# S5 blocks inside the SSD of a hybrid layer: separate buffers, earlier stores and loads, another order on ScalarE

## The diff under test

- The phase table E of an S5 block has two buffers; the block's second product writes over its own table (T3 is gone).
- v has a buffer of its own name, V, which lies over the first bytes of Yb; U of a block is free when its sy job is evacuated. The next Yb waits for the v store.
- sbu comes a step earlier, sy four steps behind it in all blocks; gelu runs at the head or the end of a step by the position in the group.
- The diagonal matrices of groups 1 to 3 are made by GpSimd ahead of the u stage, stored in DRAM and loaded at step 13 of each group.
- The stores of b, u and the K tables are issued earlier by SyncE, the loads of the first S5 blocks behind them; Tz is cleared and filled at steps 2 and 3.
- The second difference matrix and the second exponential of a step move behind the late matmuls and the state copy.
- v is loaded into other buffers at step 61, the glu jobs run at steps 64 to 67, and two of the four loads of om go behind the loads of x.

```diff
@@ -236,7 +237,8 @@
     assert cv.off == 80896
-    kbuf = [Carver(o_).get([128, 4, 128], BF16) for o_ in (51200, 52224, 108480, 25600, 26624, 27648, 103808, 104832)]
+    kbuf = [Carver(o_).get([128, 4, 128], BF16) for o_ in (80896, 31712, 108480, 25600, 26624, 27648, 103808, 104832)]
+    stg = [Carver(51200 + 1024 * k).get([128, 4, 128], BF16) for k in range(3)]
     cv = Carver(69632, 81920)
@@ -246,11 +248,12 @@
     cv = Carver(84928, 94144)
-    T1, T2, T3 = [cv.get([128, 2, 256], F32) for _ in range(3)]
-    E = cv.get([128, 2, 256], F32)
+    T1, T2 = [cv.get([128, 2, 256], F32) for _ in range(2)]
+    E = [cv.get([128, 2, 256], F32) for _ in range(2)]
     fin = [cv.get([128, 16, 16], F32)]
...
     Yb = cv.get([128, 2, 272], F32)
+    V = Carver(97216).get([128, 2, 272], BF16)
     U = [cv.get([128, 2, NB], BF16) for _ in range(2)]
@@ -280,8 +283,8 @@
     sgl = [cv.get([128, 512], F32) for _ in range(2)]
-    vch = hflat[:, 4 * NT:4 * NT + 8192].rearrange("p (k j b) -> p k j b", k=4, j=8)
-    vsm = hflat[:, 4 * NT + 8192:8 * NT].rearrange("p (k j b) -> p k j b", k=4, j=4)
+    vch = [Carver(o_).get([128, 8, 256], BF16) for o_ in (84928, 89024, 97216, 101312)]
+    vsm = Carver(93120, 94144).get([128, 4, 4, 16], BF16)
 
@@ -537,10 +540,17 @@
     def s5_in(i):
-        return 3 + 7 * i // 2
+        return 2 + 7 * i // 2
 
     def s5_out(i):
-        return s5_in(i) + (3 if i % 2 else 4)
+        return s5_in(i) + 4
+
+    def gelu_at(i):
+        K = s5_out(i) + 1
+        s = K % 17
+        if s and (s - 1) % 4 == 1:
+            return K + 1, 0
+        return K, 1 if s and (s - 1) % 4 == 3 else 0
 
@@ -579,9 +589,8 @@
                 add_jobs((K_, 3), ("sbu", 0, 0, i_))
-        if K_ >= 66 and K_ < 70:
-            n0_, n1_ = ((0, 4), (4, 8), (8, 14), (14, 20))[K_ - 66]
-            add_jobs((K_, 3), *[("glu", 0, n_ // 4, n_ % 4) for n_ in range(n0_, n1_)])
+        if 64 <= K_ < 68:
+            add_jobs((K_, 3), *[("glu", 0, n_ // 4, n_ % 4) for n_ in range(5 * (K_ - 64), 5 * (K_ - 63))])
         if K_ < NK_ and s_:
@@ -744,7 +753,11 @@
             sp.dma_start(out=esc[:, d0:d0 + n], in_=EB[r:r + 24, c0:c0 + n]).then_inc(sem("dst"), 16)
+        sp.wait_ge(sem("bblk"), 4)
+        sp.dma_start(out=b_scr, in_=Bblk).then_inc(sem("bst"), 16)
         for scr, t, last in ((asc, PA, "PA2"), (vsc, PV, "PV2")):
+            if last == "PV2":
+                u_out_sp()
             sp.wait_ge(sem("d_act"), D_ACT[last])
@@ -766,10 +779,22 @@
 
-    def diag_pool(g, ccs):
+    def diag_pool(ccs):
         for cc in ccs:
             for k in range(4):
-                pool.tensor_scalar(out=diag[:, cc, k, :], in0=ident, scalar1=cwb[:, g, cc, k:k + 1], scalar2=None, op0=ALU.mult).then_inc(sem("diag"), 1)
+                pool.tensor_scalar(out=diag[:, cc, k, :], in0=ident, scalar1=cwb[:, 0, cc, k:k + 1], scalar2=None, op0=ALU.mult).then_inc(sem("diag"), 1)
+
+    def diag_scr_pool():
+        pool.wait_ge(sem("c_id"), 32)
+        for n in range(15):
+            g, cc = 1 + n // 5, n % 5
+            for k in range(4):
+                i = pool.tensor_scalar(out=stg[n % 3][:, k, :], in0=ident, scalar1=cwb[:, g, cc, k:k + 1], scalar2=None, op0=ALU.mult)
+            i.then_inc(sem("dgw"), 1)
+            pool.wait_ge(sem("dgw"), n + 1)
+            if n:
+                pool.wait_ge(sem("dgst"), 16 * n)
+            pool.dma_start(out=dg_scr[g - 1, :, cc], in_=stg[n % 3].rearrange("p a b -> p (a b)")).then_inc(sem("dgst"), 16)
 
@@ -802,22 +827,21 @@
         if i >= 2:
-            sp.wait_ge(sem("v_out"), 32 * (i - 1))
-            wait_full(sp, "sy", 0, 1, i - 2)
+            wait_evac(sp, "sy", 0, 1, i - 2)
         for q in range(2):
...
     def load_e_sp(i):
-        if i:
-            sp.wait_ge(sem("rem"), i)
-        sp.dma_start(out=E, in_=e_scr[:, i]).then_inc(sem("el"), 16)
+        if i >= 2:
+            sp.wait_ge(sem("hist"), i - 1)
+        sp.dma_start(out=E[i % 2], in_=e_scr[:, i]).then_inc(sem("el%d" % (i % 2)), 16)
 
...
         for q in range(2):
-            sp.dma_start(out=v_scr[:, 2 * i + q], in_=U[i % 2][:, q, 0:272]).then_inc(sem("v_out"), 16)
+            sp.dma_start(out=v_scr[:, 2 * i + q], in_=V[:, q]).then_inc(sem("v_out"), 16)
 
@@ -825,41 +849,60 @@
         for i in range(16):
-            if K == s5_out(i) + 2:
+            if K == gelu_at(i)[0] + 1:
                 store_v_sp(i)
-        for i in range(1, 16):
-            if K == s5_in(i) - 1 and i >= 2:
+        for i in range(2, 16):
+            if K == s5_out(i - 2) + 1:
                 load_u_sp(i)
-            if K == s5_in(i):
+            if K == s5_out(i - 2):
                 load_e_sp(i)
-        if K == 61:
+        if K == 3:
+            sp.wait_ge(sem("pz"), 2)
+            sp.wait_ge(sem("kst"), 128)
+            for j in range(8):
+                sp.dma_start(out=Tz[16 * j:16 * j + 16, :, 16 * j:128], in_=kt_scr[:, :, 0:128 - 16 * j]).then_inc(sem("tz"), 16)
+        if K == 60:
             sp.wait_ge(sem("fin"), 16)
...
-        if K == 62:
+        if K == 61:
...
             sp.wait_ge(sem("v_out"), 512)
+            wait_evac(sp, "sy", 0, 1, 15)
+            for kt in range(4):
+                sp.dma_start(out=vch[kt], in_=v_scr[:, 8 * kt:8 * kt + 8, :, 0:256].rearrange("j g c b -> (g c) j b")).then_inc(sem("v_in"), 16)
+            for kt in range(4):
+                sp.dma_start(out=vsm[:, kt], in_=v_scr[0:4, 8 * kt:8 * kt + 8, :, 256:272].rearrange("j g c b -> (g c) j b")).then_inc(sem("v_in"), 16)
             sp.wait_ge(sem("omst"), 192)
-            for t in range(4):
+            for t in range(2):
                 sp.dma_start(out=om[t][:, 0:9, :], in_=om_scr[:, t]).then_inc(sem("omin%d" % t), 16)
-        if K == 64:
-            wait_full(sp, "z", 3, 4, 2)
-            for kt in range(4):
-                sp.dma_start(out=vch[:, kt], in_=v_scr[:, 8 * kt:8 * kt + 8, :, 0:256].rearrange("j g c b -> (g c) j b")).then_inc(sem("v_in"), 16)
-                sp.dma_start(out=vsm[:, kt], in_=v_scr[0:4, 8 * kt:8 * kt + 8, :, 256:272].rearrange("j g c b -> (g c) j b")).then_inc(sem("v_in"), 16)
 
...
         load_rl_sp(0)
+        for b in range(8):
+            sp.wait_ge(sem("ktab"), b + 1)
+            g0 = 8 * (b // 2) + b % 2
+            sp.dma_start(out=kt_scr[:, g0:g0 + 7:2, :], in_=kbuf[b][0:16]).then_inc(sem("kst"), 16)
         sp.wait_ge(sem("xspill"), 144)
+        load_er_sp(0)
+        load_hs_sp(0)
+        load_rl_sp(1)
+        load_hs_sp(1)
+        sp.wait_ge(sem("u_out"), 64)
+        sp.wait_ge(sem("bst"), 16)
+        sp.wait_ge(sem("es"), 128)
+        load_u_sp(0)
+        load_e_sp(0)
+        load_u_sp(1)
+        load_e_sp(1)
         for q in range(2):
             sp.dma_start(out=E2s[64 * q:64 * q + 64], in_=esc.rearrange("(a q) t -> q a t", q=2)[q:q + 1, :, TP:NT].to_broadcast([64, 12, 64])).then_inc(sem("e2"), 16)
-        load_er_sp(0)
-        load_rl_sp(1)
-        load_hs_sp(0)
-        load_hs_sp(1)
+        sp.wait_ge(sem("kst"), 128)
+        sp.dma_start(out=st0, in_=s5s0_d).then_inc(sem("c_st0"), 16)
+        sp.dma_start(out=s5v, in_=s5v_d).then_inc(sem("c_st0"), 16)
 
@@ -874,14 +917,17 @@
                         load_er_sp(rho + 1)
-                if s == 0 and g:
-                    load_rl_sp(tau + 1)
+                if s == 15 and g < 3:
+                    load_rl_sp(tau + 2)
             if K and (K - 1) % 17:
...
                     load_hs_sp(B + 2)
+            if s == 13 and g < 3:
+                wait_full(sp, "conv", g, 4, 4)
+                sp.dma_start(out=diag.rearrange("p a b c -> p a (b c)"), in_=dg_scr[g]).then_inc(sem("dgl"), 16)
             if s == 2 and g < 3:
@@ -910,13 +956,13 @@
             if K == s5_in(i) + 3:
-                pool.wait_ge(sem("rem"), i + 1)
+                pool.wait_ge(sem("rem"), 2 * i + 2)
                 if i:
                     wait_full(pool, "sy", 0, 1, i - 1)
...
 
@@ -941,10 +987,14 @@
                     pool.tensor_copy(out=raw_s[:, :, :, 0:3], in_=conv0s.rearrange("p c (b k) -> p c b k", b=16)).then_inc(sem("cx"), 1)
-                if g < 3 and s in (13, 14):
-                    if s == 13:
-                        wait_full(pool, "conv", g, 4, 4)
-                    diag_pool(g + 1, range(0, 3) if s == 13 else range(3, 5))
+                if K == 2:
+                    pool.wait_ge(sem("upj"), 20)
+                    pool.wait_ge(sem("bst"), 16)
+                    pool.memset(Tz, 0.0).then_inc(sem("pz"), 1)
+                    pool.wait_ge(sem("kst"), 128)
+                    pool.wait_ge(sem("dst"), 240)
+                    pool.wait_ge(sem("u_out"), 64)
+                    pool.memset(hist[:, :, 0:1], 0.0)
             if s in (5, 9, 13) and K < NK_:
@@ -1038,7 +1088,7 @@
             if m == 0:
-                pe.wait_ge(sem("diag"), 20 * (g + 1))
+                pe.wait_ge(sem("dgl" if g else "diag"), 16 * g if g else 20)
```

(102 more changed lines are left out.)

## What the kernel has to compute

```python
x = x + 0.5 * swiglu(rmsnorm(x), gate1, up1, down1)
u, z, xbc, dt = split(rmsnorm(x) @ w_in)
# S5: 32 groups of 16 channels, each a 64-dim complex diagonal state
bu = einsum('blgh,gph->lbgp', u, bbar)            # complex
s[l] = abar * s[l-1] + bu[l]                      # associative scan
v = gelu(Re(C s) + d * u)
o5 = v * sigmoid(v @ w_glu + b_glu)
# SSD: 24 heads of 64, 4 groups of B and C, state 128, chunks of 128
xs, B, C = silu(causal_conv4(xbc))
y = (C B^T * decay) (xs * dt) + C h * exp(acum);  h = h * chunk_decay + B^T (...)
o_ssd = rmsnorm_group((y + D * xs) * silu(z))
x = x + concat(o5, o_ssd) @ w_out
x = x + 0.5 * swiglu(rmsnorm(x), gate2, up2, down2); return rmsnorm(x)
```

## Baseline

| what | value |
|---|---|
| time, median of 3 runs | 1976.94 us (lowest 1975.47) |
| profiled execution, its own time | 1979.46 us |
| its span, slowest core (all cores) | 1978.4 us (1962.9 to 1978.4) |
| granted TensorE clock, mean, all cores | 0.930 to 0.936 |
| TensorE busy | 1722.5 us (87%) |
| VectorE, ScalarE, GpSimd busy | 957.0, 667.2, 564.1 us |

### One profiled run, no edit

One profiled execution on the slowest core, in us unless ns is written; L12 is line 12 of the kernel. 1 busy time (PEld: TensorE's weight loads), 2 busy tenths in 40 slices (PEclk: granted clock), 3 DMA queues, 4 the chain that ended last, 5 costly groups with the idle time before them and its releaser, 6 DMA issues.

```text
span 1978.4 us, 32086 instructions; the slowest of 8 cores (1962.9 to 1978.4 us)
## 1 busy us (share of the span) xinstructions
PE 1722.5 (87%) x10193; PEld 860.3 (43%) x10193; DVE 957.0 (48%) x1788; ACT 667.2 (34%) x1125; POOL 564.1 (29%) x792
## 2 busy tenths in 40 slices
PE   5999999999974977788688788848999999999997
PEld 1454564644541333333233333313445555645545
DVE  3653333345520768676658657644235432323345
ACT  3421111134332465465455455523112111111234
POOL 1685010076031445445535644321001000100000
PEclk9999999999987989799889888968999999999999
DMA  8803460022525633633533344576205050400012
GB/s 191 169 22 73 67 94 3 1 41 74 117 53 128 121 88 71 138 87 85 122 78 85 92 98 92 112 179 205 43 1 97 7 91 1 83 14 1 20 59 99
DMA packets 127372, 158.24 MB, mean 80 GB/s; under 512 B 21756, under 2 KB 98396, under 8 KB 125020
## 3 DMA queue, kind: packets, MB, share of 16 engines
q1 hardware_dynamic: 103948, 102.53, 19.7%
q0 software_dynamic: 23264, 53.67, 15.8%
HBM read 158.77 MB, written 46.86 MB: 104 GB/s over the span
## 4 chain that ended last, share of the span: by engine, by line
PE 71%; DVE 7%; issue 6%; DMA 5%; ACT 5%; SPq 3%; POOL 2%; DVEq 0%; ACTq 0%; POOLq 0%
PE ps L400 16%; PE ps L434 15%; PE ps L427 15%; PE ps L1031 9%; PE ps L1534 6%; PE ps L1044 3%; DMA arena<-b_scr 2%; DMA x<-xT 2%; PE ps L329 2%; PE ps L1764 2%; DVE h L337 1%; DVE ps L1375 1%; PE ps L1101 1%; POOL arena L772 1%; PE ps L1142 1%
## 5 line engine op out<-in xcount | busy, mean ns | idle before, releaser
L427 PE MATMUL ps<-h,arena 128*128 128x464 bf16 (+1 forms) x1760 | 354.0, 343 | 10.3 <-DVE h L337 7.6
L490 DVE TENSOR_TENSOR arena<-ps,arena 128x464 bf16<-128x464 f32 (+1 forms) x220 | 131.3, 597 | 461.4 <-PE ps L434 384.1
L434 PE MATMUL ps<-h,arena 128*128 128x464 bf16 (+1 forms) x1760 | 351.6, 343 | 0.0
L458 ACT ACTIVATE arena<-ps 128x464 f32<-128x464 f32 (+1 forms) x220 | 114.6, 522 | 641.5 <-PE ps L427 627.1
L400 PE MATMUL ps<-arena 128*128 128x464 bf16 (+1 forms) x1760 | 322.9, 342 | 3.1 <-DVE arena L490 2.0
L1031 PE MATMUL ps<-h,arena 128*128 128x512 bf16 (+1 forms) x1280 | 286.6, 377 | 42.0 <-ACT arena L1204 24.9
L474 DVE SCALAR_TENSOR_TENSOR x<-ps,x 128x464 f32<-128x464 f32 (+1 forms) x320 | 190.7, 598 | 118.5 <-PE ps L400 111.5
L427 PEld LDWEIGHTS ps<-h,arena 128*128 128x128 bf16 x1760 | 172.1, 98 | 158.0 <-issue 17.6
L400 PEld LDWEIGHTS ps<-arena 128*128 128x128 bf16 x1760 | 171.5, 98 | 147.6 <-issue 7.2
L434 PEld LDWEIGHTS ps<-h,arena 128*128 128x128 bf16 x1760 | 172.4, 98 | 142.4 <-issue 1.6
L1031 PEld LDWEIGHTS ps<-h,arena 128*128 128x128 bf16 x1280 | 114.4, 107 | 179.5 <-issue 97.7
(11 more groups left out here) (260 smaller groups left out, 2009.6 us busy)
## 6 DMA issues: line engine op xcount, KB each, us to landing
x<-esc SPq DMA_DIRECT2D x32, 384.0 KB, 6.0
x<-ssd SPq DMA_DIRECT2D x64, 192.0 KB, 3.2
ssds<-x SPq DMA_DIRECT2D x64, 192.0 KB, 2.1
arena<-ffn_wg POOLq DMA_DIRECT2D x22, 512.0 KB, 12.4
arena<-ffn_wu POOLq DMA_DIRECT2D x22, 512.0 KB, 14.2
arena<-ffn_wd POOLq DMA_DIRECT2D x22, 512.0 KB, 23.2
arena<-w_ssd POOLq DMA_DIRECT2D x8, 1024.0 KB, 14.5
x<-x_scr SPq DMA_DIRECT2D x8, 1024.0 KB, 16.0
```

Of the source, the lines that this page charges most:

```text
L427: mm = pe.matmul(pg[:, :w], wg_s(b, fc)[:, kc * 128:(kc + 1) * 128], h[:, kc, t0:t0 + w], start=(kc == 0), stop=(kc == 7))
L434: mm = pe.matmul(pu[:, :w], wu_s(b, fc)[:, kc * 128:(kc + 1) * 128], h[:, kc, t0:t0 + w], start=(kc == 0), stop=(kc == 7))
L458: act.activation(out=sg[n % 2][:, :w], in_=ps[n % 2][:, :w], func=AF.Silu).then_inc(sem("sgd"), 1)
L490: dve.tensor_tensor(out=actb[T % 2][:, fc, :w], in0=ps[2 + n % 2][:, :w], in1=sg[n % 2][:, :w], op=ALU.mult).then_inc(sem("prod"), 1)
```

## Timing with the edit

The kernel now needs 2.6% less time.

The changed kernel takes 1924.36 us (median of 4 runs, 1920.68 to 1930.63) where the kernel before took 1976.2 us beside it: a ratio of 0.9744, 95% interval 0.9711 to 0.9777, faster. Some executions of any kernel fall into a slower state of the chip; the ratios leave them out and the medians do not, which puts a median up to 2.4 us too high. The profiled execution took 1923.3 us, its slowest core 1922.3 us; the eight cores lie between 1888.2 and 1922.3 us, at mean granted clocks from 0.942 to 0.951. Before they lay within 16 us of each other.

What follows compares the result with a forecast made beforehand. TensorE was taken to bound the kernel nearly everywhere, with 200 us of waits between 590 and 1360 us. Gains of 71 us, less 5 to 10 and 10 given back, net about 54: 1923 us, 8 in 10 between 1893 and 1957.

Steps and rivals of the forecast that it cites:

- The early S5 loads: SSD with S5 jobs: block loads go out a step or more earlier, ending two 24.5 us TensorE stops on b_scr; 24 us.
- The order of the second exponential: SSD steps: no gain term; VectorE waiting for the second decay matrix in 32 pairs, 1.5 to 2 us each, gives 1980 us.
- Gelus beside a table switch: SSD steps: saved ScalarE table loads end 25.8 us of TensorE waits at an exponential; put at 6 us.
- The head: Start of the SSD stretch: K-table stores go out earlier, so TensorE's 24.9 us wait for an evacuation shrinks; 20 us off.
- the give-back: Ahead of the first SSD weights: 60 diagonal products with stores overrun GpSimd's 48.3 us gap by 5 to 10 us.
- Diagonals from DRAM: SSD stage: loading the diagonals takes away TensorE's 8.6 us wait for GpSimd.
- v loaded at step 61: End of the SSD stage: earlier loading of v takes away a 12.7 us wait; nothing more added there.
- The next waits: TensorE runs sooner into its following waits, for the Silus and exponentials; 10 us given back.

## Review

### Why the prediction was right, and which of its steps were not

The prediction was 1923 us with 1893 to 1957 us; measured were 1924.36 us, 0.9744 of the time before. That the number came so close is luck: terms of its sum that were too small and terms that were too large, some 40 us on either side, cancelled. The effects below are differences of ratios to the kernel before, times 1978 us.

**The main cause.** TensorE bounds the kernel, and the gain is the waits it lost in the middle of the SSD stage, with the clock that they cost. Between the third and the 59th of the 64 chunk steps the listed waits fell from 126 to 80 us and the busy time, for the same work, from 480.3 to 460.2 us, as the granted clock rose from 0.87 to 0.91. Two parts carry it. With only the loads of the S5 blocks put back to their late places the kernel is 40 us slower and waits 53.4 us for the blocks' input matrices (b_scr). With only the order of the second difference matrix and exponential put back it is 36 us slower. With both put back it is 65 us slower than the changed kernel, which is slower than the kernel before (1.0071).

**The early S5 loads, put at 24 us.** Right in its mechanism, too small: undone alone they cost 40 us. The term took over the two stops of the kernel before; with the blocks at their new places and the loads late there are four, and 53.4 us of waits. The clock has little part in it: of 38 to 44 us that the middle gets longer on three of the cores, 3 to 8 us are busy time.

**The order of the second exponential, put at nothing.** This step failed in its sign. The prediction gave it no term in the sum and named it as the way in which the time could get worse, because VectorE would wait for the second matrix at the head of the next step. VectorE does: its idle time ahead of the mask product rose from 23.2 to 61.6 us. But VectorE isn't the bound. What counts is that the second difference matrix needs the PSUM banks of the first, so that in the old place TensorE stands until ScalarE has done the first exponential with its table load. With the old order put back into the changed kernel these waits are 21.2 us in the middle steps, against 3.1 in the new order and 9.4 in the kernel before, whose gelus stood elsewhere. Such stops are short and many, and they cost clock as well: after one of 2.49 us eight matmuls ran at 1.2 GHz and took 3.59 us for 1.89 us, and its step was 5.8 us longer. The middle gets 12 to 17 us more of busy time by them.

**Gelus beside a table switch, put at 6 us.** A little small: undone alone they cost 10 us, for 14 table loads of 1.283 us (60 for 46). The reason given was only in part right. The prediction took the 25.8 us that TensorE waited for exponentials as the waits that the table loads make; 11.7 us of them were one stop behind a DMA load, which grew to 28.0 us. With the gelus put back in the middle of the step the waits for exponentials between the third and the 59th chunk step are 6.0 us against 3.1, while the projections' waits for ScalarE's evacuations rise from 9.0 to 25.5 us. The Trainium skill, ScalarE: Activation LUTs, section "What ACT_TABLE_LOAD costs", gives about 1283 ns for the load and about 1380 ns of drain with it. The trace here agrees on the 1283 ns and shows no such drain: a gelu at 849.68 us takes 0.66 us, the next load starts at 850.35 and its exponential at 851.64 us. By an estimate from the page's 2.66 us the 14 loads would weigh 37 us of ScalarE, by the trace 18; the measurement decides.

**The head, put at 20 us, with 5 to 10 us given back by the diagonals.** The wait of 24.9 us, for an evacuation that stood behind the stores of the K tables, did go. With the diagonals of the later groups built at the group boundaries again, so that nothing is stored ahead of the u stage, on the slowest cores the first chunk step comes 25.4 us earlier than in the kernel before and the third 17.9 us: the 20 us were about right. What was mis-sized is the give-back. Fifteen blocks of four products and a store took 62.5 us in a gap of 48.3, because each block costs 2.3 us of products and then 0.6 us until its writes are seen and 0.6 us of issue, and some wait for the store before. TensorE waited 15.4 us for the memset behind them, and the first chunk step came 16.7 us later, the third 17.3. So in the changed kernel the lead is 8.7 us at the first chunk step and 0.6 us at the third.

**Diagonals from DRAM, put at 8.6 us.** The wait went, but the part as a whole loses: with the diagonals built at the group boundaries again the kernel is 11 us faster, 1917.18 us, since the waits there are 8.1 us and the head is 16.7 us earlier.

**v loaded at step 61, put at 12.7 us.** This step failed. With v and the glu jobs back at their old steps the kernel is 15 us faster, 1917.17 us. The wait for v is replaced by a longer one: 192 KB of decode state are queued behind 4.3 MB of v and SSD output and take 30.4 us, and TensorE stands for 28.0 us in place of 11.7. The price was the wait for v alone, without asking what the transfer collides with at its new place.

**The next waits, 10 us given back.** A new one of 14.1 us is seen, VectorE waiting for the v store that now guards the output buffer of the S5 blocks, behind 2 MB of weights; how much of it is lost for good wasn't tried.

By the ratios, the two main parts give 65 us and the gelus 10, the diagonals take 11 and the end 15: 49 us, beside 51 measured. Set beside the forecast, loads, order and gelus were put at 30 us and gave 75, some 45 us too low; the diagonals net of their give-back and the end were put at about 14 us and took 26, some 40 us too high. The experiments undo parts one by one, so this sum is an account and not a proof; the moves of the input jobs and the earlier stores at the head were not undone alone, and the intervals leave each of the smaller effects uncertain by some 7 to 10 us.

### What to carry to other kernels

Where TensorE is the bound, price a stop by its wait and by the busy time behind it at half clock, and count the stops: here ten short ones of 21.2 us in all brought 12 to 17 us of busy time, four long ones of 53.4 us only 3 to 8. When jobs of several engines alternate on one PSUM bank pair, put work of TensorE that needs nothing between the two uses, and let an engine with slack wait instead. Before a load is moved earlier, look at what small and urgent transfer will then stand behind it on the same queue. Work made ahead of time on a slow engine has to fit its gap with the store and the issue of every block counted.

### What the runs showed of the hardware

- With the old order of the exponentials a 2.49 us stop of TensorE was followed by 6 us at a granted clock of 0.51, after 9 us at 1.00; in the changed kernel the window of 39 us with the 28 us stop has 0.61.
- Issues on SyncE's queue are not always short: the four issues of v's large loads at the end took 24.73 us together when v was loaded late, and a store of the decode state (ssds) 16.38 us when it was loaded early, where such a store takes 0.33 us in calm stretches.
- The v store of a block (68 KB for each of its two parts) is a piece of 2.78 us in the chain of waits of the kernel before, at 792.35 us, ahead of that group's weights. In the changed kernel it went out together with 2 MB of weights from GpSimd's queue and held VectorE until 797.08 us, 17 us after its issue.
- The eight cores run the same program, and end within 16 us of each other before and within 34 us after. At the first chunk step they lie between 650.3 and 658.9 us before and between 640.1 and 652.0 after, at the 61st between 1281.8 and 1304.2 before and between 1224.3 and 1256.5 after.
